# Moving the front end of a mixer tile into the attention loop of the tile before it

### What does this kernel compute?

```python
def reference(x, ...):                       # x (16, 4096, 1024) float32
    hn = rms_norm(x, mix_norm_g)
    q, k, v, gu, gv = split(hn @ w_in)       # 1024 -> 2560, five parts of 512
    q = rms_norm(q per head of 64, q_norm_g); k = rms_norm(k per head of 64, k_norm_g)
    # mixture of causal windows (128, step 1), (512, step 4), (2048, step 16),
    # combined by their softmax denominators
    attn = dilated_mixture_attention(q, k, v)            # 8 heads
    gated = chunked_spatial_gating(gu, gv, ...)          # gelu(u) * (W_s rms_norm(gelu(v)) + b), chunks of 128
    merged = concat([rms_norm(attn), rms_norm(gated)])
    x = x + merged @ w_out
    return x + peer_ffn(rms_norm(x), ...)    # product keys, 8 heads, top 16 of 16384 experts
```

### What does the change do?

The front of a tile becomes a generator, `front_gen`, in 20 steps. `back(T)` holds the loop and tail of tile T and draws steps of `front_gen(T + 1)` between the batches of its loop, 24 steps spread over the batches; what is left is drawn after the last batch. The PSUM banks are divided anew: the attention output has two of its own, and the front, the gating product and the out projection share three (`Fp`), so the projection runs in two parts, 3 and 2 columns of 512. `qT`, `ug` and `vgn` get two buffers, and the tail's squares a tile `sq2` of their own. The load of x moves from one tile ahead in the old order to the generator's first step. The helpers `mm`, `tr`, `actf`, `tt_`, `ts_`, `red`, `cp` and `ld`, which record one operation each, move from the FFN stage to the top. Removed lines of the old front and loop, which stand in the listing above, are left out of the diff.

```diff
@@ -296,18 +327,19 @@
...
+            sq2 = sb("sq2", [128, 512], F32, pm); r_sq2 = Res()
-            qT = sb("qT", [128, 4, 128], BF, pm); r_qT = Res()
+            qT = [sb(f"qT{i}", [128, 4, 128], BF, pm) for i in range(2)]; r_qT = [Res(), Res()]
-            ug = sb("ug", [128, 512], F32, pm); r_ug = Res()
+            ug = [sb(f"ug{i}", [128, 512], F32, pm) for i in range(2)]; r_ug = [Res(), Res()]
-            vgn = sb("vgn", [128, 512], BF, pm); r_vgn = Res()
+            vgn = [sb(f"vgn{i}", [128, 512], BF, pm) for i in range(2)]; r_vgn = [Res(), Res()]
...
@@ -322,157 +354,161 @@
...
             psT = ps("psT", [128, 8, 128], BF, pm); r_psT = Res()
-            proj = ps("proj", [128, 2560], F32, pm); r_pb = [Res() for _ in range(5)]
             psS = ps("psS", [128, 2, 4, 128], F32, pm); r_psS = [Res(), Res()]
-            psO = proj[:, 0:1024].rearrange("p (h c) -> p h c", c=128)
-            psZ = proj[:, 1024:1536].rearrange("p (g c) -> p g c", c=128)
-            psY = proj[:, 1536:2560]
+            psOt = ps("psO", [128, 8, 128], F32, pm); r_pO = [Res(), Res()]
+            psO = psOt[:]
+            Fp = ps("Fp", [128, 1536], F32, pm); r_F = [Res(), Res(), Res()]
+            psZ = Fp[:, 0:512].rearrange("p (g c) -> p g c", c=128)
+            psY = Fp[:, 512:1536]
 
...
             tiles = [(s, i) for s in range(nseq) for i in range(NT)]
 
-            def load_x(T):
+            def front_gen(T):
                 s, i = tiles[T]
                 r0 = s * S + i * 128
-                dma(lambda e, T=T, r0=r0: e.dma_start(out=xt[T % 2][:], in_=x[r0:r0 + 128, :]), writes=[r_xt[T % 2]])
+                xs = xt[T % 2]; rx = r_xt[T % 2]
+                sl = T % 2
+                ld(xs[:], x[r0:r0 + 128, :], [rx])
+                yield
+                actf(sq[:], xs[:], AF.Square, [rx], [r_sq])
+                cp("dve", xb[:], xs[:], [rx], [r_xb])
+                yield
+                red(ssx[:], sq[:], [r_sq], [r_ssx])
+                rsqrt_chain(rstd[:], ssx[:], D, [r_ssx], r_rstd)
+                for k in range(8):
+                    tr(psT[:, k, :], xb[:, k * 128:(k + 1) * 128], ident_bf[:], [r_xb, r_c], [r_psT])
+                yield
+                actf(xT[:], psT[:], AF.Copy, [r_psT], [r_xT])
+                yield
+                for n in range(3):
+                    for k in range(8):
+                        mm(Fp[:, n * 512:(n + 1) * 512], xT[:, k, :], w_in_b[:, k, n * 512:(n + 1) * 512], k == 0, k == 7,
+                           [r_xT, r_win], [r_F[n]])
+                    yield
+                actf(sq[:], Fp[:, 0:1024], AF.Square, [r_F[0], r_F[1], r_rstd], [r_sq], scale=rstd[:])
+                actf(Va[:, i, :, 0:64], Fp[:, 1024:1536].rearrange("p (h c) -> p h c", c=64), AF.Identity, [r_F[2], r_rstd], [r_V[i]],
+                     scale=rstd[:])
+                yield
+                red(ss16[:], sq[:].rearrange("p (h c) -> p h c", c=64), [r_sq], [r_ss16])
+                rsqrt_chain(rs16[:], ss16[:], 64, [r_ss16], r_rs16)
+                ts_("dve", rs16[:], rs16[:], rstd[:], None, ALU.mult, None, [r_rs16, r_rstd], [r_rs16])
+                yield
+                for hh in range(2):
+                    tt_("dve", qkn[:, hh * 512:(hh + 1) * 512].rearrange("p (h c) -> p h c", c=64),
+                        Fp[:, hh * 512:(hh + 1) * 512].rearrange("p (h c) -> p h c", c=64),
+                        rs16[:, hh * 8:(hh + 1) * 8].unsqueeze(2).to_broadcast([128, 8, 64]), ALU.mult, [r_F[hh], r_rs16], [r_qkn])
+                yield
+                for n in range(2):
+                    for k in range(8):
+                        mm(Fp[:, n * 512:(n + 1) * 512], xT[:, k, :], w_in_b[:, k, (3 + n) * 512:(4 + n) * 512], k == 0, k == 7,
+                           [r_xT, r_win], [r_F[n]])
+                    yield
+                for k in range(8):
+                    tr(psT[:, k, :], qkn[:, k * 128:(k + 1) * 128], ident_bf[:], [r_qkn, r_c], [r_psT])
+                yield
+                actf(qT[sl][:], psT[:, 0:4, :], AF.Copy, [r_psT], [r_qT[sl]])
+                actf(kT[:, :, i * 128:(i + 1) * 128], psT[:, 4:8, :], AF.Identity, [r_psT, r_c], [r_kT[i]], scale=gqk[:])
+                yield
+                actf(ug[sl][:], Fp[:, 0:512], AF.Gelu, [r_F[0], r_rstd], [r_ug[sl]], scale=rstd[:])
+                yield
+                actf(vg[:], Fp[:, 512:1024], AF.Gelu, [r_F[1], r_rstd], [r_vg], scale=rstd[:])
+                yield
+                actf(sq[:, 0:512], vg[:], AF.Square, [r_vg], [r_sq])
+                yield
+                red(ss4[:], sq[:, 0:512].rearrange("p (g c) -> p g c", c=128), [r_sq], [r_ss4])
+                rsqrt_chain(rs4[:], ss4[:], 128, [r_ss4], r_rs4)
+                yield
+                tt_("dve", vgs[:].rearrange("p (g c) -> p g c", c=128), vg[:].rearrange("p (g c) -> p g c", c=128),
+                    rs4[:].unsqueeze(2).to_broadcast([128, 4, 128]), ALU.mult, [r_vg, r_rs4], [r_vgs])
+                yield
+                tt_("pool", vgn[sl][:], vgs[:], gvn[:], ALU.mult, [r_vgs, r_c], [r_vgn[sl]])
+                yield
 
             cnt = {"ps": 0, "p": 0}
-            load_x(0)
-            for T, (s, i) in enumerate(tiles):
+
+            def back(T, filler):
+                s, i = tiles[T]
                 r0 = s * S + i * 128
                 xs = xt[T % 2]; rx = r_xt[T % 2]
-                if T + 1 < len(tiles):
...
-                items = []
+                sl = T % 2
                 lo = max(0, i - 16)
                 kts = list(range(lo, i + 1))
-                for h in range(8):
-                    for a in range(0, len(kts), 4):
-                        items.append((h, kts[a:a + 4]))
+                items = [(h, kts[a:a + 4]) for h in range(8) for a in range(0, len(kts), 4)]
 
                 def emit_st(it):
                     h, batch = it
-                    sl = cnt["ps"] % 2; cnt["ps"] += 1
+                    ssl = cnt["ps"] % 2; cnt["ps"] += 1
                     pl = cnt["p"] % NP; cnt["p"] += 1
                     pr, hp = h // 2, h % 2
-                    for b, j in enumerate(batch):
-                        op("pe", lambda e, sl=sl, b=b, j=j, pr=pr, hp=hp: e.matmul(
-                            out=psS[:, sl, b, :], lhsT=kT[hp * 64:(hp + 1) * 64, pr, j * 128:(j + 1) * 128],
-                            rhs=qT[hp * 64:(hp + 1) * 64, pr, :], start=True, stop=True),
-                           reads=[r_kT[j], r_qT], writes=[r_psS[sl]])
+                    for b_, j in enumerate(batch):
+                        mm(psS[:, ssl, b_, :], kT[hp * 64:(hp + 1) * 64, pr, j * 128:(j + 1) * 128], qT[sl][hp * 64:(hp + 1) * 64, pr, :],
+                           True, True, [r_kT[j], r_qT[sl]], [r_psS[ssl]])
                     nb = len(batch)
-                    op("act", lambda e, sl=sl, pl=pl, nb=nb: e.activation(out=Pb[:, pl, 0:nb, :], in_=psS[:, sl, 0:nb, :],
...
+                    for b_, j in enumerate(batch):
+                        mm(psO[:, h, 0:65], Pb[:, pl, b_, :], Va[:, j, h, :], j == kts[0], j == kts[-1],
+                           [r_P[pl], r_V[j]], [r_pO[h // 4]])
+
+                n_f = 24.0
+                pace = n_f / max(1, len(items))
+                acc = 0.0
                 pls = [emit_st(items[0])]
                 for n in range(len(items)):
                     if n + 1 < len(items):
                         pls.append(emit_st(items[n + 1]))
                     emit_pv(items[n], pls[n])
+                    acc += pace
+                    while filler is not None and acc >= 1.0:
+                        acc -= 1.0
+                        if next(filler, "done") == "done":
+                            filler = None
+                if filler is not None:
+                    for _ in filler:
+                        pass
+                op("dve", lambda e: e.reciprocal(out=rden[:], in_=psO[:, :, 64]), [r_pO[0], r_pO[1]], [r_rden])
+                tt_("dve", attf[:].rearrange("p (h c) -> p h c", c=64), psO[:, :, 0:64],
+                    rden[:].unsqueeze(2).to_broadcast([128, 8, 64]), ALU.mult, [r_pO[0], r_pO[1], r_rden], [r_attf])
+                actf(sq2[:], attf[:], AF.Square, [r_attf], [r_sq2])
+                red(ssa[:], sq2[:], [r_sq2], [r_ssa])
...
+                    mm(psZ[:, g, :], wsT[:, g, :], vgn[sl][:, g * 128:(g + 1) * 128], True, True, [r_wsT, r_vgn[sl]], [r_F[0]])
...
+                        mm(psY[:, n * 512:(n + 1) * 512], mT[:, k, :], w_out_b[:, k, n * 512:(n + 1) * 512], k == 0, k == 7,
+                           [r_mT, r_wout], [r_F[1 + n]])
...
+            for _ in front_gen(0):
+                pass
+            for T in range(len(tiles)):
+                back(T, front_gen(T + 1) if T + 1 < len(tiles) else None)
             S_.barrier()
```

(116 more changed lines are left out.)

### What does the profiler show before the change?

How to read it: one execution, slowest core, us unless ns; L and a number is a source line. 1 busy time by engine, 2 the same in 40 slices (tenths; PEclk the granted TensorE clock), 3 DMA queues, 4 the chain that set the end, 5 groups by cost and what they waited for, 6 DMA issues and landing times.

```text
span 17732.7 us, 286250 instructions; the slowest of 8 cores (17543.4 to 17732.7 us)
## 1 busy us (share of the span) xinstructions
PE 12678.1 (71%) x77603; PEld 7525.9 (42%) x78784; DVE 8369.4 (47%) x24723; ACT 5657.5 (32%) x10573; POOL 4448.8 (25%) x8261
## 2 busy tenths in 40 slices
PE   0045555545555378888888888888888888988889
PEld 0022333223333245554555455555555555555555
DVE  1123333323333456555555555555555565555552
ACT  1234444334444232323232323232323232232232
POOL 0000000000000034343434343333333343333333
PEclk9966555666555689998999899988889897777887
DMA  7600000000000056665666566656665565655666
GB/s 249 243 19 13 13 13 13 15 17 15 13 13 13 30 167 208 200 204 184 205 204 203 185 206 203 204 181 197 201 196 193 192 209 188 196 177 191 195 194 212
DMA packets 1238261, 2559.78 MB, mean 144 GB/s; under 512 B 76656, under 2 KB 77168, under 8 KB 1235696
## 3 DMA queue, kind: packets, MB, share of 16 engines
q1 hardware_dynamic: 1236720, 2541.39, 43.9%
HBM read 2406.87 MB, written 134.22 MB: 143 GB/s over the span
## 4 chain that ended last, share of the span: by engine, by line
PE 41%; DMA 19%; DVE 17%; ACT 11%; issue 9%; POOL 1%; DVEq 1%; SPq 1%; ACTq 0%; POOLq 0%
PE ps_psH L503 13%; DMA sb_Ug<-utb 12%; PE ps_big L503 11%; DVE sb_Ag L521 5%; PE ps_psF L503 4%; PE ps_psS L408 3%; DMA sb_vst<-e_v 3%; ACT sb_Pb L413 3%; DVE sb_Bg L515 2%; PE ps_proj L426 2%; DVE sb_Pb L417 2%; PE ps_proj L357 2%; DMA sb_x1p<-x1s 2%; PE ps_proj L467 2%; DVE sb_Ag L515 2%
## 5 line engine op out<-in xcount | busy, mean ns | idle before, releaser
L515 POOL TENSOR_TENSOR sb_Ct<-sb_Gt,sb_WTb 128x128 bf16<-128x128 bf16 x8192 | 4366.6, 554 | 7499.8 <-PE ps_big L503 3952.3
L503 PE MATMUL ps_psH<-sb_XnT,sb_Ug 128*128 128x256 bf16 x32768 | 4587.7, 287 | 503.2 <-DMA sb_Ug<-utb 485.8
L503 PE MATMUL ps_big<-sb_Vg,sb_Ct 128*128 128x512 bf16 x15425 | 4404.0, 401 | 717.0 <-POOL sb_Ct L515 458.1
L503 PEld LDWEIGHTS ps_psH<-sb_XnT,sb_Ug 128*128 128x128 bf16 x32768 | 3270.8, 103 | 1910.3 <-issue 1132.7
L510 ACT ACTIVATE sb_Gt<-ps_psH 128x256 bf16<-128x256 f32 x4096 | 1564.8, 383 | 6647.4 <-PE ps_psH L503 5196.1
L503 PEld LDWEIGHTS ps_big<-sb_Vg,sb_Ct 128*128 128x128 bf16 x16384 | 1562.4, 101 | 2117.4 <-issue 1547.2
L521 DVE TENSOR_SCALAR sb_Ag<-sb_iota_bf,sb_pickF 128x128 bf16<-128x128 bf16 x4096 | 1392.8, 340 | 444.6 <-DVE sb_Ag L521 0.6
L426 PE MATMUL ps_proj<-sb_Va,sb_Pb 128*128 128x65 bf16 x6528 | 678.0, 237 | 1177.6 <-DVE sb_Pb L417 1172.5
L417 DVE TENSOR_TENSOR sb_Pb<-sb_Pb,sb_amask 128x512 bf16<-128x512 bf16 (+3 forms) x1920 | 764.2, 402 | 1388.7 <-ACT sb_Pb L413 1386.6
L413 ACT ACTIVATE sb_Pb<-ps_psS 128x512 bf16<-128x512 f32 (+3 forms) x1920 | 1013.1, 533 | 1105.3 <-PE ps_psS L408 932.4
L393 POOL TENSOR_TENSOR sb_vgn<-sb_vgs,sb_gvn 128x512 bf16<-128x512 f32 x64 | 80.8, 1263 | 4919.6 <-DVE sb_vgs L389 4919.6
(11 more groups left out here) (118 smaller groups left out, 10757.4 us busy)
## 6 DMA issues: line engine op xcount, KB each, us to landing
sb_Ug<-utb SPq DMA_DIRECT2D x2048, 512.0 KB, 5.0
sb_Vg<-vbb SPq DMA_DIRECT2D x2048, 512.0 KB, 4.2
sb_ust<-e_uT SPq DMA_DIRECT2D x64, 1024.0 KB, 6.3
sb_vst<-e_v SPq DMA_DIRECT2D x64, 1024.0 KB, 8.3
utb<-sb_ubs SPq DMA_DIRECT2D x64, 512.0 KB, 2.8
vbb<-sb_vbs SPq DMA_DIRECT2D x64, 512.0 KB, 3.4
sb_xt<-x SPq DMA_DIRECT2D x64, 512.0 KB, 4.1
x1s<-sb_x SPq DMA_DIRECT2D x64, 512.0 KB, 2.9
```

What stands on the lines that cost most here:

```text
L503: op("pe", lambda e: e.matmul(out=out_, lhsT=lhsT, rhs=rhs, start=start, stop=stop), reads, writes)
L515: op(eng, lambda e: e.tensor_tensor(out=out_, in0=in0, in1=in1, op=alu), reads, writes)
```

### How long did it take before?

| | |
|---|---|
| time, median of 3 runs | 18072.3 us (17602.84 to 18076.58) |
| profiled execution | 17734.26 us |
| its span, slowest core | 17732.7 us |
| busy: PE, DVE, ACT, POOL | 71%, 47%, 32%, 25% of the span |
| mean granted TensorE clock of that core | 0.791 |
| chain that ended last: PE, DMA, DVE, ACT, issue | 41%, 19%, 17%, 11%, 9% |

### What was predicted before the run?

It took the mixer's serial tiles as the bound: 25 us removed against 28 us of loop growth, +3 us per tile, +200 us over 64 tiles on some 17,650; forecast 17,800 us, between 17,250 and 18,300.

### Faster or slower?

New time over old: 1.017, so slower.

The change makes the kernel slower: 1.017 of the time before, 95% interval 1.0107 to 1.0232. The median is 18207.91 us (17962.23 to 18521.18, 10 runs) against 18030.21 us (17602.84 to 18198.77, 10 runs). In some executions the cores of one die run at a lower granted clock, which lengthens the FFN stage and by up to about 100 us the mixer, so the ratio is of the executions without this, the medians are of all, and the experiments are compared by the mixer stage on a core that ran it at a mean granted clock of 0.60 to 0.64.

What follows compares the result with a forecast made beforehand.

Steps and rivals of the forecast that it cites:

- about 25 us per full tile leave the path: Full mixer tile, residual add to first P·V: of 27.6 us about 3 stay, some 25 go.
- the loop grows by about 28 us: Attention loop holding the front: projection 8, Sqrts 11, Gelus 5, other ScalarE work 4 us; net +3 us per full tile.
- The share of the loads: ScalarE in the loop: each Sqrt and Gelu pays a 1.28 us table load in and another back.
- PE was to pay 8 us for the projection: The front's projection in the loop: 10.7 us of PE less about 3 us of bubbles filled, 8 us.
- the short tiles lose "about the same": Short mixer tiles: about +3 us as in full ones, since table loads grow likewise and x lands late.
- The late x: Short tiles: the x load lands late; no size of its own given.
- the whole comes to 17,800 us: Whole kernel: forecast 17,800 us, between 17,250 and 18,300.
- The prediction's own sum: Whole kernel: +200 us over 64 tiles, on some 17,650 us.
- Staying within 2%: Whole kernel: time within 2% of before, chance 0.45, against slower 0.27 and faster 0.28.
- The way to the other side: Mixer: waits overlap, PE runs ahead at a higher clock, 10 us less per tile, near 17,200 us; faster had 0.28.
- the rival cause: Experiments' second theory: in-order queues cost, with split projection, ScalarE held for VectorE and late x; no chance given.
- neither theory: Experiments' two theories: table loads between Exps, 5250 to 5400 us with interleaving undone; or in-order queues and split, 5450 or above.

Runs made afterwards that it cites:

- The same replacement in the serial kernel: Kernel before the change with the front's Sqrts replaced by Copy and its Gelus by Identity: mixer 4877 us, 189 less than before.
- the run without loads: Changed kernel with the front's Sqrts replaced by Copy and its Gelus by Identity: mixer 4562 us, 797 less than with the loads.

### Why was the prediction wrong, and what of it held?

The main cause of the slowdown is the table loads of ScalarE. Moving the front's three Sqrts and two Gelus between the Exps of the attention loop raised the loads in the mixer from 256 to 752, and nearly all of them are on the critical path: taking 625 of them away, with every operation left in its place, took 797 us off the mixer, 1.275 us each, where one load lasts 1.283 us. The mixer as a whole had grown by 294 us, from 5066 to 5360. The same replacement in the serial kernel took 189 us off its mixer, so the added loads account for about 608 us; apart from them the pipelining gains 315 us (4562 against 4877), and 608 - 315 is 293, the loss within rounding.

Point by point:

- That about 25 us per full tile leave the path: right. From the residual add to the first P·V product fell from 27.6 to 2.8 us.
- That the loop grows by about 28 us, so that a full tile loses 3 us: right in kind and size. A full tile went from 90.2 to 92.1 us. The share of the loads was counted at about 13 us, two for each Sqrt and Gelu; the tile without them is 11.7 us shorter (80.4 us). The rest, about 15 us for the projection, the evictions and the waits for VectorE, agrees with the remainder only as a whole. One part is known to be off: PE was to pay 8 us for the projection, 10.7 less 3 of idle time filled, and its busy time for it rose from 10.9 to 13.4 us a tile; how much of that is on the path was not measured.
- That the short tiles lose "about the same", 3 us: this is the step that failed. They lost 11.1 us in tiles 0 to 3 of a sequence, then 8.1, 6.9 and 3.1, which is 223 of the 294 us. The loads are not what differs: the added ones cost 10.1 us in tiles 0 to 3 and 8.7 in full ones. The overlap differs. Before the change the loop of a full tile took about 44 us, in which the front can be hidden; the eight batches of tiles 0 to 3 took 4.6 to 8.3 us, and the front's own chain is longer than that. With the front's loads left out of both kernels the pipelining gained 6.8 us in a full tile and nothing in tiles 0 to 3 (52.0 us against 51.0), so there the loads come on top in full. With the front drawn after the loop, and so with four loads a tile, tiles 0 to 3 took 54.1 us, against 64.8 interleaved and 53.7 before. The late x, which the prediction named without a figure, cost 4.7 us of these tiles: with x loaded one tile earlier they took 60.1 us, and the mixer 83 us less.
- That the whole comes to 17,800 us: too low by 408 against the median of 18207.91. The prediction's own sum, 200 us on 17,650, is 17,850, and it gives no reason for the 50 less. The mixer grew by 294 in place of 200. The rest, 264 us, is the start of the sum: 17,650 is the low end of the times before, whose median was 18072.3 us when the forecast was made (18030.21 with the later runs). So 17,800 stood below that median, a gain as a time, while the steps behind it add up to a loss. Low end against low end the start was sound: the lowest time rose from 17602.84 to 17962.23 us, 112 above the sum.
- Staying within 2% was put first. The ratio is 1.017, inside that, but a clear loss by its interval (1.0107 to 1.0232).
- The way to the other side, that PE runs ahead through the waits, the denser projection gets the higher clock, and each tile takes 10 us less than counted: it did not happen. PE waits up to 4.2 us at a time for the masked probabilities in the full tiles, since the loop looks one batch ahead; over the mixer these waits are 1801.6 us, and 1024.7 without the front's loads. The mean granted clock in the mixer rose only from 0.60 to 0.62. It takes the loads away to get those 10 us: a full tile then took 80.4 us, 11.7 less.

On the price of one load: the trace shows the next activation 0.01 to 0.02 us after a load of 1.28 us has ended, and the run without loads gave 1.275 us for each. The Trainium skill, "ScalarE: Activation LUTs", section "What ACT_TABLE_LOAD costs", gives about 1283 ns for the load, which agrees, and a drain of about 1380 ns more for every switch, 2.66 us in all; that drain is not seen here, and the measurement decides. The Trainium skill, "ScalarE: Activation LUTs", section "Rules for kernel authors", says to do all of one table set before switching; the serial order before the change came near that, with four loads a tile, and the interleaving undid it.

The new division of the PSUM banks, which cuts the projection in two, was the rival cause. With only the interleaving undone and the new banks kept, the mixer took 5124 us, 58 more than before: under 1 us a tile, net of what the new order and the second buffers give.

### What carries over to other kernels?

Before work is interleaved on ScalarE, list the table that each of its functions needs and count the switches of the new order, not only the busy time: here an interleaving that hid 25 us per full tile brought eight more loads of 1.28 us. A stage to be hidden needs a loop with room for it: in the shortest tiles the interleaving gained nothing even without the front's loads (52.0 us against 51.0), in full ones 6.8 us. A kernel that interleaves in the long tiles only was not run. When a load is moved into a pipeline step, check that it still starts early enough for its first reader. And take the start of a sum from the same kind of time, lowest or median, as the forecast that it is added up to.

### What had not been expected

That undoing the interleaving alone would bring the mixer within 58 us of the kernel before was in neither theory; both put it at 5250 us or more. And the idle share of ScalarE said nothing of the cost: a table load in this loop costs nearly its full length although ScalarE is busy only half of the time, 797 us gained for 802 us of loads removed. Each load stands ahead of an Exp for which PE waits, through mask and P·V: without the front's loads that wait of PE fell by 777 us, from 1801.6 to 1024.7.
